# Second mixer of a two-layer decoder step: one output tile summed early, output weights loaded early, two norm tiles turned together

## The chip, the cores and the metric

The kernel runs on one NeuronCore of a Trainium2 chip. The metric is the device time of one execution in microseconds (us). Three runs of the kernel before took 1325.39, 1329.2 and 1329.25 us, the median is 1329.2. Engines are called TensorE (PE; its weight loads are listed apart as PEld), VectorE (DVE), ScalarE (ACT), GpSimd (POOL) and SyncE (SP, which issues most of the DMA transfers). Each runs its own program in order and waits on semaphores.

## The reference

A decoder trunk of two layers runs one step for 512 prompt tokens and 8 sample tokens that share all weights (width 1024, all in float32). Layer 0 is an mLSTM mixer and is not touched here. Layer 1 is the second mixer:

```
x1   = layer 0 (mixer, memory attention, output projection, norm, experts, norm)
k,v  = x1 @ w_kv                         # six heads, two key maps of 64, values of 128
q,mq = x1 @ w_in_b
p    = softmax(q1.k1) - lam * softmax(q2.k2)      # prompt: causal; samples: 2048 paged keys and their own
tok  = rms_norm(p @ v) * g * (1 - lam_init)       # six heads of 128
mem  = softmax(mq . mem_k) @ mem_v                # four heads of 64, prompt and samples
x2   = layer_norm(alpha * x1 + concat(tok, mem) @ w_out)
y    = layer_norm(alpha * x2 + experts(x2))       # 16 experts in 4 groups, 2 chosen per token
```

## The kernel before, in words

Tokens lie in five tiles: four prompt tiles of 128 rows and one tile with the 8 sample rows; `ORDER` (line 71) takes the sample tile first. `CAT` [128, 8, 520] holds the mixer's result with features on the partitions: slices 0 to 5 are the six heads, 6 and 7 the four memory heads, columns 0 to 511 the prompt and 512 to 519 the samples. There are eight accumulation banks `PB`.

**The second mixer (lines 1689 to 2545)** is one block. TensorE's work is written as a list `items` (line 1776): units of the projection (16 matmuls each, four units for each 256 columns of weights), then 24 turns, then the tail. A turn handles one head and one query tile of the prompt: "weights" turns the softmax weights, "values" multiplies them with the values. Between turns stand the last projection units. A second list, `stream` (line 1794), holds the samples' work in pieces: keys of 32 groups of pages, values of 32, and for the samples' memory attention the scores (`cms`), turning (`cmt`), product with the memory values (`cmv`) and the last step (`cmf`), each for samples 0 to 3 and 4 to 7. A planner (lines 1818 to 1851) walks over the items with assumed costs and landing times and puts each piece ahead of an item (`before[k]`); all engines follow this one order. For the memory values it assumes a landing as for any page.

After the 24th turn come: the memory scores of heads 0 and 1 (`mem_scores`, line 2159), ScalarE's square root for the norm of all six heads (line 2348), VectorE's scaling of a head (line 2533), its turn on TensorE ("post", line 2221) and ScalarE's copy into CAT (line 2353), head by head. The pieces `cmv` and `cmf` stand between these. Then four memory heads: "mem" turns the softmax weights (and scores head n+1), "memv" multiplies them with the memory values; ScalarE copies the result to CAT (line 2361) and the next head's scores wait for that copy.

**Places in memory.** Pages of past keys and values go through four places `PGS` of 12 KB per partition at offset 0; load n goes to place n % 4. The samples' memory keys (loads 64, 65) and memory values (loads 66, 67) are the last four loads. Projection weights lie in `W2`, four places of 8 KB from 49152 on. The output weights `WOUT0` (two halves of 16 KB, offset 16384) lie over the pages. SP's order of loads is `plan` (line 1868): each page load follows the piece that uses its place's former content; the last entry, ("out", 0) (lines 1876, 1957), waits until all pages, memory scores and memory products are through, and then loads both halves. POOL writes k and v of the layer out once all projection units have been emptied (line 1964).

**The output projection and norm** is `output_and_norm(l)` (line 1032), called for both layers. For each tile i of `ORDER`, TensorE sums over eight slices of CAT into two banks of 512 columns (line 1071; the sample tile with line 1075), banks 0, 1 for even i and 2, 3 for odd i; from the third tile on it first waits until VectorE has emptied these banks two tiles ago. VectorE adds the residual (1130, 1135) and norms; the norm's parameters are loaded at the start of the block (line 1046). TensorE turns tile i-1 behind tile i (`transpose_tile`, line 972). Logits of the router follow, and then routing and experts. SP loads the first experts' weights here: experts 0 and 3, and after the projection 1 and 2, since places 1 and 2 of that ring lie over the output weights.

Of the kernel before, what the change touches and what calls it, by code (L numbers as in the profile page):

```python
# [21 lines left out]
P = 128  # L22
# [108 lines left out]
def build(nc, I, O, stop=None):  # L131
    ctx = ExitStack()
    with ctx:
# [31 lines left out]
        WOUT0 = at("WOUT0", 16384, [P, 2, KC, 512])  # L165
        PB = [ctx.enter_context(nc.psum_tensor(f"bank{i}", [P, 512], F32)) for i in range(8)]
# [858 lines left out]

        mem1_w, mem1_x, mem1_ready, mem1_out, mem1_kept = (sem(n) for n in ("mem1_w", "mem1_x", "mem1_ready", "mem1_out", "mem1_kept"))
# [4 lines left out]
        def output_and_norm(l):  # L1031

            with ExitStack() as st:
# [6 lines left out]
                def w_out(c):  # L1040
                    return WOUT0[:, c, :, :]
                with nc.Block() as block:
                    @block.sync
                    def _(sp):
                        for c, name in enumerate(("ln_mix_g", "ln_mix_b")):
                            sp.dma_start(GB[:, c, :], I[name][l:l + 1, :].broadcast_to([P, D])).then_inc(ln_in, 16)
                        for e in (0, 3):
                            load_w13(sp, l, e, e)
# [8 lines left out]
                        for e in (1, 2):  # L1057
                            load_w13(sp, l, e, e)

                    @block.tensor  # L1060
                    def _(pe):
                        pe.wait_ge(wout_in, 32 * (l + 1))
                        for i in range(NT + 1):
                            if i < NT:
# [3 lines left out]
                                for c in range(2):  # L1068
                                    for k in range(KC):
                                        if t < PT:  # L1070
                                            last = nc.tensor.matmul(PB[2 * (i % 2) + c][:, :], CAT[:, k, t * P:(t + 1) * P],  # L1071
                                                                    w_out(c)[:, k, :], start=(k == 0), stop=(k == KC - 1))
                                            continue
                                        for j in range(4):
                                            last = nc.tensor.matmul(PB[2 * (i % 2) + c][32 * j:32 * j + NB, 0:P], CAT[:, k, SEQ:TOK],
                                                                    w_out(c)[:, k, j * P:(j + 1) * P], start=(k == 0), stop=(k == KC - 1))
# [43 lines left out]
                    def _(dve):  # L1120
# [4 lines left out]
                        for i, t in enumerate(ORDER):  # L1125
                            dve.wait_ge(mm_ready, m0 + i + 1)
                            r = rows(t)
                            for c in range(2):
                                if t < PT:
                                    last = nc.vector.scalar_tensor_tensor(X[:, t, 512 * c:512 * c + 512], X[:, t, 512 * c:512 * c + 512],  # L1130
                                                                          ALPHA, PB[2 * (i % 2) + c][:, :], ALU.mult, ALU.add)
                                    continue
                                for j in range(4):
                                    x = X[0:NB, t, 512 * c + j * P:512 * c + (j + 1) * P]
                                    last = nc.vector.scalar_tensor_tensor(x, x, ALPHA, PB[2 * (i % 2) + c][32 * j:32 * j + NB, 0:P], ALU.mult, ALU.add)
# [638 lines left out]

# [15 lines left out]
        cost = {"tile": 3.6, "unit": 3.6, "weights": 2.0, "values": 1.4, "post": 2.0, "mem": 3.0, "memv": 3.5}  # L1791
# [26 lines left out]
        for kind, n in items:  # L1818
            mine = []
            while at_stream < len(stream):  # L1820
# [9 lines left out]
                else:  # L1830
# [9 lines left out]
                    if due > now and (kind != "post" or stream.index(("pf", 1)) <= at_stream):  # L1840
# [17 lines left out]
        for k, (kind, n) in enumerate(items):  # L1858
            for piece in before[k]:
                if piece[0] in ("own", "pt"):  # L1860
                    piece_after[piece] = on_bank.get(3)
                    on_bank[3] = piece
            if kind in ("tile", "unit"):
# [5 lines left out]
        for (kind, n), mine in zip(items + [("end", 0)], before):  # L1869
            for piece in mine:  # L1870
                load = load_of(piece)
                if load is not None and piece[-1 if piece[0] == "k" else 0] in (1, "v") and load + 4 < NLOAD:
# [3 lines left out]
        plan.append(("out", 0))  # L1876
# [4 lines left out]
        page_count = [[0, 0, 0, 0]]  # L1881
        for n in range(NLOAD):
            row = list(page_count[-1])
            row[n % 4] += 16 if n >= 4 * PAGES else 64
# [9 lines left out]
        def page_slot(n):  # L1894
            return PGS[:, n % 4, :]
# [8 lines left out]
        def head_rows(hh):  # L1904
            return slice(DM * (hh % 2), DM * (hh % 2) + DM)

# [4 lines left out]
        with nc.Block() as block:  # L1911
            @block.sync
            def _(sp):
# [10 lines left out]
                def load(n):  # L1924
                    if n >= 4 * PAGES:
                        q, g = divmod(n - 4 * PAGES, 2)
                        sp.wait_ge(*place_free(n - 4))
                        sp.dma_start(page_slot(n)[:, 0:4 * MT * NMEM].rearrange("p (b m n) -> p b m n", b=4, m=MT),
                                     I[("cmK", "cmV")[q]][1][:, 4 * g:4 * g + 4, :, :]).then_inc(page_in[n % 4], 16)
# [19 lines left out]
                for what, n in plan:  # L1949
# [714 lines left out]
```

## Time and profile before

| | us |
|---|---|
| three runs | 1325.39, 1329.2, 1329.25 |
| the profiled execution | 1322.12 |
| its span | 1320.3 |
| TensorE, busy in matmuls | 1101.7 (83%) |
| VectorE, busy | 395.9 (30%) |
| ScalarE, busy | 259.8 (20%) |

Times in the rows below are in us from the start of the span. In a timeline a row gives the start, the duration from the first to the last of the merged instructions, engine, line, operation, what is written from what, shapes and count; brackets tell how long the engine had been idle before it and what released it.
### The profile page before, as it was taken

The numbers are of one execution on the slowest core, as the hardware profiler recorded it, in microseconds if no ns is written. First come the engines' busy times: TensorE is split into PE (matmuls) and PEld (weight loads), VectorE is DVE, ScalarE is ACT, GpSimd is POOL, SyncE is SP. The second block draws the span as 40 slices with busy tenths as digits, with TensorE's granted clock in tenths as the row PEclk, the third lists the DMA queues.
The fourth block names the chain that finished last, engine by engine and source line by source line (L and its number), as shares of the span: only waits on it lengthen the run. The fifth ranks groups of instructions, "written<-read, shape, count | busy, mean of one in ns | idle before, by whom it ended". The sixth has DMA issues, their size and how long they took to land. (4 is left out here: it accounts for less than half of the span.)

```text
span 1320.3 us, 22081 instructions
## 1 busy us (share of the span) xinstructions
PE 1101.7 (83%) x8836; PEld 689.5 (52%) x8836; DVE 395.9 (30%) x1034; ACT 259.8 (20%) x686; POOL 57.7 (4%) x75
## 2 busy tenths in 40 slices
PE   7899999968994999917999888998876993699860
PEld 5688888854454333306887755554543442233210
DVE  2132223333534111136010023344333336011118
ACT  2122222113011111133110022223342101111014
POOL 4000000000002000030000000000000002000012
PEclk9999999979998899968999889999877997799885
DMA  9944442155626999999999955999623704899934
GB/s 335 407 151 120 120 120 81 45 172 227 272 103 246 343 400 410 339 337 319 356 351 351 340 178 186 351 358 353 251 106 119 287 0 186 312 374 374 420 127 187
DMA packets 131414, 333.91 MB, mean 253 GB/s; under 512 B 9951, under 2 KB 67472, under 8 KB 121710
## 3 DMA queue, kind: packets, MB, share of 16 engines
q1 hardware_dynamic: 115630, 274.98, 57.8%
q0 software_dynamic: 9200, 34.39, 6.6%
q10 hardware_dynamic: 6480, 23.10, 4.5%
q8 instruction: 71, 1.16, 0.3%
q14 instruction: 33, 0.27, 0.1%
HBM read 288.25 MB, written 44.19 MB: 252 GB/s over the span
## 5 line engine op out<-in xcount | busy, mean ns | idle before, releaser
L1359 PE MATMUL bank<-W,XT 128*32 128x512 f32 x1408 | 160.9, 610 | 6.3 <-DMA W<-in_w13f 3.9
L2141 PE MATMUL bank<-XT,W 128*128 128x260 f32 x448 | 113.1, 409 | 4.7 <-DVE CAT L2399 3.2
L1071 PE MATMUL bank<-WOUT,CAT 128*128 128x512 f32 x256 | 111.6, 594 | 0.0
L2141 PEld LDWEIGHTS bank<-XT,W 128*128 128x128 f32 x448 | 88.5, 203 | 27.6 <-issue 8.2
L1359 PEld LDWEIGHTS bank<-W,XT 128*32 128x32 f32 x1408 | 44.9, 113 | 106.8 <-issue 103.2
L485 PE MATMUL bank<-XT,WH 128*128 128x260 f32 x448 | 100.0, 384 | 0.0
L485 PEld LDWEIGHTS bank<-XT,WH 128*128 128x128 f32 x448 | 84.5, 190 | 13.3
L485 PE MATMUL bank<-WH,XT 128*128 128x256 f32 x384 | 84.0, 379 | 0.0
L1381 PE MATMUL bank<-WD,GT 128*32 128x512 f32 x704 | 80.0, 595 | 1.6 <-DVE GT L1455 1.6
L1071 PEld LDWEIGHTS bank<-WOUT,CAT 128*128 128x128 f32 x256 | 48.0, 190 | 57.9 <-issue 57.8
L485 PEld LDWEIGHTS bank<-WH,XT 128*128 128x128 f32 x384 | 72.5, 190 | 10.0 <-issue 0.4
L1348 PE MATMUL bank<-C,CAT 128*128 128x128 f32 x176 | 25.8, 293 | 42.0 <-DMA CAT<-XS 42.0
L1447 DVE TENSOR_TENSOR XT<-bank,XT 128x256 f32<-128x256 f32 x22 | 9.3, 424 | 161.0 <-ACT XT L1422 161.0
L1992 PE MATMUL bank<-PGS,QD 128*32 128x128 f32 x1536 | 48.6, 279 | 6.1 <-DMA PGS<-in_KP 6.1
L1348 PEld LDWEIGHTS bank<-C,CAT 128*128 128x128 f32 x176 | 20.3, 148 | 59.2 <-DMA CAT<-XS 42.5
L2081 PE MATMUL bank<-PGS,CAT 128*32 128x384 f32 x512 | 47.3, 491 | 4.2 <-DMA PGS<-in_VP 4.2
L1992 PEld LDWEIGHTS bank<-PGS,QD 128*32 128x32 f32 x1536 | 41.5, 112 | 14.1 <-issue 12.6
L2141 PE MATMUL bank<-WV,XT 128*128 128x256 f32 x192 | 45.8, 394 | 1.7 <-ACT XT L987 1.7
L1381 PEld LDWEIGHTS bank<-WD,GT 128*32 128x32 f32 x704 | 20.8, 109 | 45.7 <-issue 43.7
L1209 POOL DMA_INDIRECT XS<-X,SLU x20 | 19.0, 949 | 524.8 <-DVE SLU L1292 519.3
L2141 PEld LDWEIGHTS bank<-WV,XT 128*128 128x128 f32 x192 | 36.8, 196 | 8.0 <-ACT XT L987 1.8
L1422 ACT ACTIVATE XT<-bank 128x256 f32<-128x256 f32 x22 | 8.5, 385 | 157.9 <-PE bank L1359 157.9
(401 smaller groups left out, 1275.5 us busy)
## 6 DMA issues: line engine op xcount, KB each, us to landing
W<-in_w13f SPq DMA_DIRECT2D x32, 2048.0 KB, 12.7
PGS<-in_KP SPq DMA_DIRECT2D x128, 384.0 KB, 5.2
PGS<-in_VP SPq DMA_DIRECT2D x128, 384.0 KB, 5.2
WD<-in_w2f SPq DMA_DIRECT2D x32, 1024.0 KB, 13.6
WH<-in_w_a SPq DMA_DIRECT2D x13, 1024.0 KB, 11.1
CAT<-XS ACTq DMA_DIRECT2D x22, 512.0 KB, 10.0
XS<-CAT POOLq DMA_DIRECT2D x19, 512.0 KB, 15.5
WOUT<-in_w_out SPq DMA_DIRECT2D x4, 2048.0 KB, 13.1
```

What stands on the lines that cost most here:

```text
L485: last = nc.tensor.matmul(PB[u["bank"]][:, 0:u["w"]], u["lhsT"](w, k), u["rhs"](w, k), start=(k == 0), stop=(k == KC - 1))
L1071: last = nc.tensor.matmul(PB[2 * (i % 2) + c][:, :], CAT[:, k, t * P:(t + 1) * P], w_out(c)[:, k, :], start=(k == 0), stop=(k == KC - 1))
L1209: nc.gpsimd.indirect_dma_start(XS, bass.IndirectOffsetOnAxis(ap=SLU[0:rows(t), q, t:t + 1], axis=0), X[0:rows(t), t, :], None).then_inc(xs ...
L1348: last = nc.tensor.transpose(PB[k // 4][:, (k % 4) * P:(k % 4 + 1) * P], XG[:, g % 3, k * P:(k + 1) * P], ident)
L1359: last = nc.tensor.matmul(PB[2 + g % 2][32 * j:32 * j + 32, :], XGT[:, g % 2, k, 32 * j:32 * j + 32], W13[:, LANES[l][g][j] % WRING, k, :] ...
L1381: last = nc.tensor.matmul(PB[5 + c][32 * j:32 * j + 32, :], GT[:, g % 2, k, 32 * j:32 * j + 32], WD2[:, LANES[l][g][j] % WRING, k, c * 512 ...
L1422: nc.scalar.activation(SIL[:, g % 2, :], PB[2 + g % 2][:, 0:FE], ACT.Silu).then_inc(s_ready, 1)
L1447: nc.vector.tensor_tensor(GA[:, g % 2, :], PB[2 + g % 2][:, FE:2 * FE], SIL[:, g % 2, :], ALU.mult).then_inc(g_ready, 1)
L1992: last = nc.tensor.matmul(bank[32 * j:32 * j + 32, q * P:(q + 1) * P], QD[:, i, 4 * g + j, :], page[:, j, i, :], start=(i == 0), stop=(i = ...
L2081: last = nc.tensor.matmul(PB[6 + c][32 * j:32 * j + 32, 0:384], weight, v, start=(p == 0), stop=(p == PAGES))
L2141: last = nc.tensor.matmul(PB[u["bank"]][0:u["m"], 0:u["w"]], u["lhsT"](w, k), u["rhs"](w, k), start=(k == 0), stop=(k == KC - 1))
```

## The change

Four edits, all for layer 1 (the output projection of layer 0 is as before):

1. **One tile's output summed early.** New items ("part", h), h = 0 to 5, multiply slice h of CAT for prompt tile 0 with the output weights into banks 6 and 7. Parts 0 and 1 stand behind the first memory head, 2 ahead of the second head's product, 3 behind it, 4 and 5 likewise with the third head. In the output projection this tile adds only slices 6 and 7. The first part waits for the samples' memory attention to leave the banks (`cf_done`) and for the output weights.
2. **Output weights loaded early.** They get two places of their own: the first half lies over the first two projection places (49152) and waits for the last projection unit, the second half (32768) lies over page places 2 and 3 and waits for all pages of values. The memory values then can't use places 2 and 3; they go to 0 and 1, behind the memory keys, wait for the memory scores that read these (`ss_ready`), and stand behind the output weights in SP's order.
3. **Four heads turned early.** The norm's square root is split: heads 0 to 3 behind turn 16, heads 4 and 5 at the end. VectorE scales heads 0 to 3 at turns 17 to 20, and their turns on TensorE stand behind turns 18 to 21, in bank 3. With these items in the list the planner places some pieces elsewhere: the sum of squares (`sq`) stands ahead of a projection unit that it stood behind, the first `cmv` stands ahead of the values of the last turn, the second ahead of the last head's turn, `cmf` ahead of "mem" 0 and "memv" 0.
4. **Two tiles turned together.** In `output_and_norm(1)` nothing is turned behind the second tile; the sample tile and prompt tile 0 are turned behind the third. The third tile takes banks 0 and 1 as before. Experts 0 and 1 are loaded first, 2 and 3 after the projection.

```diff
+        WOUT1 = [at(f"WOUT1{c}", offset, [P, KC, 512]) for c, offset in enumerate((49152, 32768))]
...
+                def out_bank(i, c):
+                    return PB[6 + c] if l == 1 and i == 1 else PB[2 * (i % 2) + c]
...
-                                    for k in range(KC):
+                                    for k in range(H if l == 1 and i == 1 else 0, KC):
...
-                            if 0 < i < NT:
-                                transpose_tile(nc, pe, ORDER[i - 1], n0 + i - 1)
+                            for j in {1: (), 2: (0, 1)}.get(i, (i - 1,)) if l in SHORT else (i - 1,):
+                                if 0 <= j < NT - 1:
+                                    transpose_tile(nc, pe, ORDER[j], n0 + j)
...
+            if n - 18 in range(POSTS):
+                items.append(("post", n - 18))
...
-        items += [("post", h) for h in range(H)]
+        items += [("post", h) for h in range(POSTS, H)]
         for hh in range(HM):
             items += [("mem", hh), ("memv", hh)]
+            if hh == 0:
+                items += [("part", 0), ("part", 1)]
+            if 0 < hh < 3:
+                items.insert(-1, ("part", 2 * hh))
+                items.append(("part", 2 * hh + 1))
...
-        plan.append(("out", 0))
+        plan += [("out", 0), ("out", 1), ("page", 4 * PAGES + 2), ("page", 4 * PAGES + 3)]
...
+            return n % 4 if n < 4 * PAGES else n % 2
...
-                        sp.wait_ge(*place_free(n - 4))
+                        sp.wait_ge(*(place_free(n - 4) if q == 0 else (ss_ready, 3 + g)))
...
-                        sp.wait_ge(page_used, 4 * PAGES)
-                        sp.wait_ge(ss_ready, 4)
-                        sp.wait_ge(so_ready, 4)
-                        for c in range(2):
-                            sp.dma_start(WOUT0[:, c, :, :], I["w_out"][1][:, :, c * 512:(c + 1) * 512]).then_inc(wout_in, 16)
+                        if n == 0:
+                            sp.wait_ge(proj_done, units[nu - 1]["n"] + 1)
+                        else:
+                            sp.wait_ge(page_used, 4 * PAGES)
+                        sp.dma_start(WOUT1[n][:, :, :], I["w_out"][1][:, :, n * 512:(n + 1) * 512]).then_inc(wout_in, 16)
...
+                    elif kind == "part":
+                        if n == 0:
+                            pe.wait_ge(cf_done, 2)
+                            pe.wait_ge(wout_in, 64)
+                        pe.wait_ge(ot_out, n + 1)
+                        for c in range(2):
+                            nc.tensor.matmul(PB[6 + c][:, :], CAT[:, n, 0:P], WOUT1[c][:, n, :], start=(n == 0), stop=False)
...
-                        if n == len(turns) - 1:
+                        if n in (16, len(turns) - 1):
                             act.wait_ge(eps_ready, 1)
                             act.wait_ge(do_out, n + 1)
-                            nc.scalar.activation(SS[:, 1, :, :], SS[:, 0, :, :], ACT.Sqrt, scale=1.0 / P, bias=EPSC[:, 0:1]).then_inc(rms_sd, 1)
+                            heads = slice(0, POSTS) if n == 16 else slice(POSTS, H)
+                            nc.scalar.activation(SS[:, 1, heads, :], SS[:, 0, heads, :], ACT.Sqrt, scale=1.0 / P, bias=EPSC[:, 0:1]).then_inc(rms_sd, 1)
...
+                        if n == 17:
+                            dve.wait_ge(rms_sd, 1)
+                            link(nc.vector.reciprocal(SS[:, 2, 0:POSTS, :], SS[:, 1, 0:POSTS, :]))
+                        if n - 17 in range(POSTS):
+                            scaled(n - 17)
```

`scaled(h)` is VectorE's scaling of one head, as it stood under "post" before.

## Rows read from the trace of the kernel before

**Rows 1.** The page, its chain that ended last.
```profile
issue 12%; DVE 2%; DMA 0%; POOL 0%; POOLq 0%; ACT 0%; DVEq 0%
```
**Rows 2.** Table of stretches: length, busy (instructions) of PE, PEld, DVE, ACT, POOL; clock; DMA.
```profile
973.20:996.60 23.40, 15.06 (x84) 10.39 (x84) 10.52 (x30) 11.19 (x28) 0.00 (x0) 0.61 0.47 161
996.60:1027.60 31.00, 21.10 (x64) 9.68 (x64) 8.41 (x22) 8.40 (x24) 0.00 (x0) 0.80 0.15 54
1027.60:1089.00 61.40, 61.17 (x280) 29.94 (x281) 23.02 (x39) 4.92 (x11) 0.00 (x0) 1.00 0.38 154
```
**Rows 3.** Groups by line and form, TensorE, 1031 to 1089.5.
```profile
L1071 PE MATMUL bank<-WOUT,CAT 128*128 128x512 f32 x128 | 55.8, 594 | 0.0
```
**Rows 4.** Timeline of the output projection.
```profile
1031.44 14.00 PE L1071 MATMUL bank<-WOUT,CAT 128*128 128x512 f32 x32
...
1033.65 2.34 DVE L1135 SCALAR_TENSOR_TENSOR X<-X,bank 8x128 f32<-8x128 f32 x8 [5.72 <-DMA GBM<-in_ln_mix_b]
```
**Rows 5.** Timeline of the memory heads, TensorE.
```profile
1003.52 1.96 PE L2167 MATMUL bank<-MEMKT,MQ 64*128 64x256 f32 x8 [0.77 <-ACT CAT L2361]
...
1009.52 3.42 PE L2245 MATMUL bank<-PMT,MEMV 128*64 128x512 f32 x4 [3.01 <-ACT PMT L2358]
...
1024.96 1.93 PE L2245 MATMUL bank<-PMT,MEMV 128*64 128x512 f32 x4 [0.78 <-DVE PMT L2542]
```
**Rows 6.** One microsecond of the second head's product; columns as in rows 2.
```profile
1010.00:1011.00 1.00, 1.00 (x2) 0.23 (x1) 0.37 (x2) 0.00 (x0) 0.00 (x0) 0.50 0.02 8
```
**Rows 7.** Timeline from the last turn's values to the first memory head, TensorE.
```profile
973.19 0.71 PE L2215 MATMUL bank<-VN,WT 128*128 128x128 f32 x4 [0.26 <-ACT WT L2338]
...
980.06 1.12 PE L2228 MATMUL bank<-C,Q 128*128 128x128 f32 x4 [3.26 <-DVE Q L2533]
981.11 1.94 PE L2056 MATMUL bank<-PGS,PST 128*32 128x256 f32 x16
984.32 1.12 PE L2228 MATMUL bank<-C,Q 128*128 128x128 f32 x4 [1.28 <-DVE Q L2533]
...
993.82 1.97 PE L2228 MATMUL bank<-C,Q 128*128 128x128 f32 x8 [0.86 <-DVE Q L2533]
996.66 1.94 PE L2240 MATMUL bank<-C,PM 128*128 128x128 f32 x8 [0.87 <-ACT CAT L2353]
```
**Rows 8.** Timeline of turns 16 to 21, single rows.
```profile
925.89 0.69 ACT L2297 ACTIVATE PW<-bank,MD 128x512 f32<-128x512 f32 x1
...
927.56 0.49 PE L2215 MATMUL bank<-VN,WT 128*128 128x128 f32 x2
...
944.63 0.90 PE L2207 MATMUL bank<-C,PW 128*128 128x128 f32 x3 [1.17 <-DVE PW L2522]
...
953.90 1.28 ACT L2282 ACT_TABLE_LOAD   x1
...
957.74 0.55 PE L2207 MATMUL bank<-C,PW 128*128 128x128 f32 x2 [3.39 <-DVE PW L2522]
...
960.21 6.01 PE L2141 MATMUL bank<-XT,W 128*128 128x260 f32 x16
```
**Rows 9.** DMA of 930 to 945: queue (packets, MB, share of engines); issues (to landing).
```profile
q1 hardware_dynamic: 1233, 5.86, 97.6%
...
PGS<-in_cmV SPq DMA_DIRECT2D x2, 1024.0 KB, 7.7
```
**Rows 10.** Line 1961, the output weights' transfers: issue durations, starts, landing.
```profile
L1961 SPq DMA_DIRECT2D WOUT<-in_w_out x2: 569/616/664, 987.4 to 988.0; - x2
...
DMA to landing us min/median/max: 8.9/12.3/15.7
```
**Rows 11.** DMA of 986 to 1003, SP's queue.
```profile
q1 hardware_dynamic: 2076, 4.19, 73.1%
```
**Rows 12.** DMA of 965 to 985, POOL's queue and its longest large write.
```profile
q0 software_dynamic: 448, 3.20, 39.1%
...
out_v<-VN POOLq DMA_DIRECT2D x1, 1536.0 KB, 8.7
```

More of the change, by code:

```diff
@@ L1046, in _ @@
                             sp.dma_start(GB[:, c, :], I[name][l:l + 1, :].broadcast_to([P, D])).then_inc(ln_in, 16)
-                        for e in (0, 3):
+                        for e in ((0, 3), (0, 1))[l]:
                             load_w13(sp, l, e, e)
@@ L1056, in _ @@
                                 sp.dma_start(WM1[:, c, :, :], I["w_mem_kv"][1][:, :, 256 * c:256 * c + 256]).then_inc(mem1_w, 16)
-                        for e in (1, 2):
+                        for e in ((1, 2), (2, 3))[l]:
                             load_w13(sp, l, e, e)
@@ L1068, in _ @@
                                 for c in range(2):
-                                    for k in range(KC):
+                                    for k in range(H if l == 1 and i == 1 else 0, KC):
                                         if t < PT:
-                                            last = nc.tensor.matmul(PB[2 * (i % 2) + c][:, :], CAT[:, k, t * P:(t + 1) * P],
+                                            last = nc.tensor.matmul(out_bank(i, c)[:, :], CAT[:, k, t * P:(t + 1) * P],
                                                                     w_out(c)[:, k, :], start=(k == 0), stop=(k == KC - 1))
@@ L1786, in build @@
                     items.append(("values", n))
+            if n - 18 in range(POSTS):
+                items.append(("post", n - 18))
         assert at_unit == nu
-        items += [("post", h) for h in range(H)]
+        items += [("post", h) for h in range(POSTS, H)]
         for hh in range(HM):
             items += [("mem", hh), ("memv", hh)]
-        cost = {"tile": 3.6, "unit": 3.6, "weights": 2.0, "values": 1.4, "post": 2.0, "mem": 3.0, "memv": 3.5}
+            if hh == 0:
[3 more added lines that the diff above has]
+                items.append(("part", 2 * hh + 1))
+        cost = {"tile": 3.6, "unit": 3.6, "weights": 2.0, "values": 1.4, "post": 2.0, "mem": 3.0, "memv": 3.5, "part": 1.8}
         stream = [("k", g, p, half) for g in range(2) for p in range(PAGES) for half in range(2)]
@@ L1819, in build @@
             mine = []
+            assert kind != "part" or at_stream == len(stream)
             while at_stream < len(stream):
@@ L1839, in build @@
                     due = max(landing[load] if load is not None else 0.0, last_at + lags.get(piece[0], 0.0))
-                    if due > now and (kind != "post" or stream.index(("pf", 1)) <= at_stream):
+                    if due > now and (kind != "post" or n < POSTS or stream.index(("pf", 1)) <= at_stream):
                         break
@@ L1862, in build @@
                     on_bank[3] = piece
+            if kind == "post" and n < POSTS:
+                piece_after[kind, n] = on_bank.get(3)
+                on_bank[3] = (kind, n)
             if kind in ("tile", "unit"):
@@ L1871, in build @@
                 load = load_of(piece)
-                if load is not None and piece[-1 if piece[0] == "k" else 0] in (1, "v") and load + 4 < NLOAD:
+                if load is not None and piece[-1 if piece[0] == "k" else 0] in (1, "v") and load + 4 < 4 * PAGES + 2:
                     plan.append(("page", load + 4))
@@ L1881, in build, with place_of @@
         page_count = [[0, 0, 0, 0]]
+        def place_of(n):
+            return n % 4 if n < 4 * PAGES else n % 2
         for n in range(NLOAD):
             row = list(page_count[-1])
-            row[n % 4] += 16 if n >= 4 * PAGES else 64
+            row[place_of(n)] += 16 if n >= 4 * PAGES else 64
             page_count.append(row)
@@ L1894, in page_slot @@
         def page_slot(n):
-            return PGS[:, n % 4, :]
+            return PGS[:, place_of(n), :]
         def place_free(n):
@@ L2222, in _ @@
                         pe.wait_ge(on_ready, n + 1)
-                        if n >= 2:
-                            pe.wait_ge(ot_out, n - 1)
+                        if n < POSTS:
+                            bank_free(piece_after[kind, n])
                         else:
-                            pe.wait_ge(do_out, len(turns) - 1 + n)
+                            pe.wait_ge(do_out, len(turns) - 1 + n % 2)
                         for i in range(PT):
-                            last = nc.tensor.transpose(PB[4 + n % 2][:, i * P:(i + 1) * P], tokens_of(n)[:, i, :], ident)
+                            last = nc.tensor.transpose(post_bank(n)[:, i * P:(i + 1) * P], tokens_of(n)[:, i, :], ident)
                         last.then_inc(ot_ready, 1)
@@ L2352, in _ @@
                         act.wait_ge(ot_ready, n + 1)
-                        nc.scalar.activation(CAT[:, n, 0:SEQ], PB[4 + n % 2][:, :], ACT.Copy, scale=SMALL[:, 10:11]).then_inc(ot_out, 1)
+                        nc.scalar.activation(CAT[:, n, 0:SEQ], post_bank(n)[:, :], ACT.Copy, scale=SMALL[:, 10:11]).then_inc(ot_out, 1)
                     elif kind == "mem":
```

30 lines of the change are left out of this document (20 added, 10 removed).

## The prediction

> **What bounds the kernel now.** I read the page first: the span is 1320.3 us in an execution of 1322.12, and the chain that ended last names almost no work [rows 1]. Program order on each engine holds this kernel together, so the change has to be costed from the timeline of its own stretch. Nothing before the output of turn 16 (about 924 us) is touched, and nothing after the last tile of the second output projection (1089 us) changes its length.
>
> The table of stretches comes next [rows 2]. From the last turn's values to the first memory head (973.2 to 996.6) and through the memory heads (996.6 to 1027.6) TensorE is busy 15.1 of 23.4 us and 21.1 of 31.0 us, at a mean granted clock of 0.61 and 0.80; no engine is full and the end is set by hand-overs. In the output projection (1027.6 to 1089.0) TensorE is busy 61.2 of 61.4 us at clock 1.00: there it is the bound. The change takes matmuls out of the full stretch and puts them, and some other work, into the loose ones.
>
> **The change, part by part.** *Output projection.* 128 matmuls of 512 columns take 55.8 us, 0.436 each [rows 3]. Tile 0 keeps 8 of its 32 (the last two of eight slices of CAT): 24 x 0.436 = 10.5 us leave. Tile 1 now takes the banks that the sample tile used, so it waits for VectorE to empty them. VectorE starts there when the norm's parameters land, 1033.65, and is through at 1035.99 [rows 4]. TensorE would be ready about 1035.0 (tile 0 starts at 1031.44, and 8 x 0.436 = 3.5): 1.0 us waited. The turns of the sample tile and of tile 0 now stand together behind tile 1, as many as before, and both tiles are normed by then. So -9.5, between -10.5 (no wait) and -8 (parameters that land later).
>
> *Six partial sums among the memory heads.* Each is 4 matmuls, 1.74 us at the full clock. The sums behind the second and third head's turns (2 and 4) fall into a gap of 3.01 us in which TensorE waits for ScalarE [rows 5]: nothing. Sums 0 and 1 stand in a gap of 0.77 us: +2.7. Sum 3 stands in the other gap of 0.77: +1.0. Sum 5 stands where TensorE had no gap: +1.7. Against this, the head's product takes 3.42 us after the 3 us gap and 1.93 where TensorE had worked before it [rows 5]; behind such a gap the granted clock is 0.50, the lower level of 1.2 GHz [rows 6]. With the gap filled I count two products at 1.93, -3.0. Net +2.4; if nothing stayed fast it would be +5.4 and more, if the first product gained too, +0.9.
>
> *Heads 0 to 3 turned inside the turns.* They leave the tail. Before, 973.19 (last values) to 996.66 (first memory head) is 23.5 us [rows 7]. What stays is the way to the first turned head (980.06 - 973.19 = 6.9), one head with one product of the memory values behind it (984.32 - 980.06 = 4.3), and the last step (996.66 - 993.82 = 2.8): 14.0, with 0.5 for scores that now start at a low clock 14.5. So -9.0.
> Inside the turns they cost little on TensorE. Head 0 stands in a full stretch, +0.65 (half of the cold 1.12); head 1 falls into a wait of 1.17 us on VectorE, nothing; head 2 and the moved sum of squares about +0.4, since that sum's square root now runs beside a projection unit [rows 8]. The early square root for heads 0 to 3, though, makes ScalarE load a table twice, 1.28 each, and take a root, with its hand-over some 0.5. It stands behind the values of turn 16, ahead of the exponentials at 925.89, and TensorE's values of turn 17 (927.56) wait for what follows these: +3.1, with no cover. The one such root in the trace, at 953.90, ends in a TensorE wait of 3.39 us [rows 8]. The last projection unit (it ended at 966.2) ends 4.2 us later, about 970.4. Bounds: 0, if the turns had slack that I don't see, and +8, if the stall drops the clock.
>
> *The output weights early, the memory values late.* This decides. Before, the memory values' two transfers were issued between 930 and 945 [rows 9] and used from 981 on [rows 7]. The change gives their two page places to the output weights and sends them, on SP's queue, behind both 2 MB output-weight transfers, of which the first waits for the last projection unit. So at 970.4 begin: 4.19 MB of output weights, then 1 MB of memory values for samples 0 to 3, then 1 MB for the rest. POOL writes out k and v (3.2 MB) from the same moment, because it waits for the same units. And the new order of the work puts the product on those values *ahead of* the last turn's values, in TensorE's program and in VectorE's. Everything that is left queues behind it: memory scores, the last two heads, all memory heads.
> When do they land? The output weights' two transfers, issued at 987.4 and 988.0, landed after 8.9 and 15.7 us [rows 10]: one behind the other, not side by side. They kept the 16 engines busy 73.1% of 17 us = 12.4 us [rows 11]; POOL's writes 39.1% of 20 us = 7.8 us, landing 8.7 us after issue with nothing beside them [rows 12]; 1 MB of memory values moves in some 2.6 us, by the 5.86 MB that this queue moved in 97.6% of 15 us [rows 9]. With 1.3 from the issue to the first bytes (my estimate: 8.7 us of landing less 7.8 of work leave about 1), 1.3 + 12.4 + 7.8 + 2.6 = 24 us. Lower bound, if POOL's writes cost the loads nothing: 15.7 + 0.6 (the second weights' issue) + 2.6 = 18.9. Upper: 18.9 + 7.8 = 26.7. I take 24, as all three streams showed full engines when alone.
> The Trainium skill, DMA: Bandwidth & Descriptors, section Queues, rings and completion order, says that an engine takes turns between the queue rows that have work, packet by packet. By that POOL's writes, whose packets are larger, finish first and the landing stays at 24; if the loads went first it would be 18.9. No row here has both queues full at once.
> TensorE reaches that product about 7.8 us after the last unit, waits some 16, and then needs 1.9 for it at half clock [rows 7]. The last turn's values, 7.0 us after the last unit before, come 25.9 after: +18.9.
>
> **Sum.** +4.2 + 18.9 - 9.0 + 2.4 - 9.5 = +7.0 us on the profiled 1322.1. The three runs (1325.39 to 1329.25, median 1329.2) lie 3 to 7 above it; on their mean, 1327.9, that gives 1335. About 0.3%, 4 us, is what a measurement of this kernel can tell from no change.
>
> **Rivals.**
> *A, the loads overlap the writes.* The values land 18.9 us after the last unit: +7.0 - 5.1 = +1.9; with the last two units of the turns at full clock, about -1. For: the writes go out while the loads come in, and no row shows the two together. Against: each alone already fills the engines. 1327 to 1330, within the bound.
> *B, faster.* The queue's transfers share the engines instead of following each other, so 1 MB of values issued 3 us after the last unit lands 8 to 12 us after it and meets TensorE about on arrival. The term of +18.9 is 12 to 16 smaller, the sum is -9 to -5: 1319 to 1323. It decides from a landing at 13 us on. For: the weights move in small packets, the values need not be cut alike. Against: the one-after-the-other landing of [rows 10].
> *C, the sums don't hide.* After the long wait TensorE is at half clock; parts at 0.87 a matmul cost 3.5 us each, those in the 3 us gaps stick out too, and the stall at turn 17 makes the next units as slow as the one at 960.21 (6.0 us [rows 8]). Then the heads give back +6 to +8 and the turns +2 to +4: 1342 to 1346. The matmuls would have been moved without being hidden: the change doing little of what it says.
>
> **Chances.** Forecast 0.45, A 0.25, B 0.13, C 0.17. Slower by over 0.3%: 0.45 + 0.17 = 0.62; within: 0.25; faster: 0.13. The range, 1322 to 1343, takes in A, the bounds of the landing (from 18.9 to 26.7, -5.1 to +2.7), the upper end of B and the lower end of C.
>
> **What would show it.** After: a TensorE wait of 10 us or more on the memory values' page places just ahead of the last turn's values; output weights landing before them; ScalarE's extra table loads at about 926 and a TensorE wait behind them; the turns of heads 4 and 5 alone behind the last turn; sums of 1.7 us between the memory heads, with their products at 1.9; the output projection near 52 us. If the wait for the values is under 5 us, my largest term is wrong and the change is faster; if the projection doesn't shrink by 8, the second one is.

## The result, and the profile after

Over 20 runs of each, the changed kernel takes 1336.9 us (1329.4 to 1348.9) against 1325.6 (1317.0 to 1332.4) before: ratio 1.0106, 95% interval 1.0084 to 1.0128. It is slower by 11.3 us, where the forecast had +7.0. Ratios leave out runs that lay over 1.5% above the fastest run of their kernel; times are medians of all runs. The profiled execution has a span of 1335.0 us; its chain names as little work as the one of [rows 1]:

```profile
issue 11%; DVE 2%; DMA 0%; ACT 0%; POOLq 0%; DVEq 0%
```

So here too the stretches have to be read. Their table for the kernel after, TensorE alone (length, busy with instructions, granted clock, DMA share, GB/s), from the values of turn 16 to the router's logits, beside [rows 2]:

```profile
926.00:974.40 48.40, 41.89 (x215) 0.75 0.27 96
974.40:1002.90 28.50, 8.43 (x72) 0.62 0.90 333
1002.90:1017.70 14.80, 10.82 (x53) 0.58 0.00 0
1017.70:1049.20 31.50, 26.77 (x92) 1.00 0.00 1
1049.20:1105.00 55.80, 52.12 (x264) 1.00 0.43 170
```

The reader is to see the second line: TensorE works 8.4 of 28.5 us while the DMA engines are 90% busy. Its cause stands in the timeline (SPq and POOL rows are issues, with the time that the issue itself took):

```profile
974.63 1.27 SPq L1992 DMA_DIRECT2D WOUT<-in_w_out  x2
975.67 0.59 POOL L1999 DMA_DIRECT2D out_k<-K  x1 [390.97 <-DVE MQ L2489]
976.25 0.80 POOL L2000 DMA_DIRECT2D out_v<-VN  x1
977.11 13.41 SPq L1959 DMA_DIRECT2D PGS<-in_cmV  x2
...
983.31 0.63 PE L2240 MATMUL bank<-C,PW 128*128 128x128 f32 x2
1001.04 1.94 PE L2089 MATMUL bank<-PGS,PST 128*32 128x256 f32 x16 [17.10 <-DMA PGS<-in_cmV]
1002.91 1.23 PE L2248 MATMUL bank<-VN,WT 128*128 128x128 f32 x4
```

Output weights, POOL's writes and memory values all start when the last projection unit ends (974.4). The product on the memory values stands ahead of the last turn's values (1002.91) and waits 17.10 us. The four transfers, with the median time from issue to landing (965 to 1003 us):

```profile
WOUT<-in_w_out SPq DMA_DIRECT2D x2, 2048.0 KB, 20.8
PGS<-in_cmV SPq DMA_DIRECT2D x2, 1024.0 KB, 19.6
out_k<-K POOLq DMA_DIRECT2D x1, 1560.0 KB, 12.1
out_v<-VN POOLq DMA_DIRECT2D x1, 1536.0 KB, 15.3
```

Alone, the weights had landed after 8.9 and 15.7 [rows 10] and `out_v` after 8.7 [rows 12]: here the first half of the weights landed after 18.5 us and the second after 23.2. Each stream slows the other.

The other place where time was lost is the output projection. ScalarE and VectorE there, and TensorE's waits:

```profile
1055.65 2.35 DVE L1144 SCALAR_TENSOR_TENSOR X<-X,bank 8x128 f32<-8x128 f32 x8 [6.33 <-DMA GBM<-in_ln_mix_b]
1058.05 14.00 PE L1078 MATMUL bank<-WOUT,CAT 128*128 128x512 f32 x32 [1.51 <-DVE X L1144]
1072.67 0.28 ACT L988 ACTIVATE XT<-bank 128x32 f32<-128x32 f32 x2 [12.81 <-PE bank L980]
1072.84 0.29 ACT L971 ACTIVATE LNSM<-LNSM 128x1 f32<-128x1 f32 x1
1073.24 0.16 DVE L965 RECIPROCAL LNSM<-LNSM 128x1 f32<-128x1 f32 x1 [6.70 <-ACT LNSM L971]
1074.78 1.09 PE L980 MATMUL bank<-C,X 128*128 128x128 f32 x8 [2.14 <-DVE X L966]
```

TensorE's wait of 1.51 us goes back to the norm's parameters, which landed late, and its wait of 2.14 us to ScalarE. VectorE had tile 0 ready for its deviation at 1065.2, but ScalarE took it at 1072.84: in its program the copy-out of the sample tile's turn (1072.67) comes first, and that turn now stands behind tile 1's 14 us of matmuls.

Every run was read by the same five stretches, in its profiled execution. **Turns**: start of turn 16's values to the end of the last projection unit. **Values**: from there to the last turn's last values. **Tail**: to the first memory head. **Heads**: to the output projection. **Output**: to the router's first logits (in g1 the six sums count here). They are differences of starts in the timeline.

| kernel | turns | values | tail | heads | output | sum |
|---|---|---|---|---|---|---|
| before | 41.8 | 7.1 | 23.5 | 31.2 | 62.2 | 165.7 |
| after | 48.5 | 28.5 | 14.8 | 31.5 | 55.8 | 179.1 |
| e1 values first | 48.1 | 15.4 | 15.2 | 35.3 | 55.8 | 169.9 |
| e2 writes late | 44.3 | 19.7 | 15.2 | 33.8 | 57.9 | 171.0 |
| e3 product late | 44.3 | 8.9 | 27.5 | 31.5 | 56.1 | 168.2 |
| e4 no early turns | 40.4 | 7.1 | 33.8 | 34.0 | 57.4 | 172.7 |
| f1 values early | 44.3 | 9.3 | 12.5 | 35.3 | 56.0 | 157.4 |
| f2 norm order | 44.3 | 29.1 | 12.5 | 34.1 | 51.8 | 171.8 |
| f3 both mended | 44.3 | 9.3 | 12.6 | 35.2 | 51.8 | 153.1 |
| f4 mended, no early turns | 41.8 | 7.1 | 23.5 | 33.8 | 51.8 | 158.0 |
| g1 sums last | 44.1 | 9.3 | 12.6 | 32.7 | 62.7 | 161.4 |
| g2 root behind copy | 41.7 | 9.3 | 12.5 | 31.5 | 51.8 | 146.9 |
| h1 (f3 again) | 44.3 | 9.3 | 12.5 | 35.2 | 51.8 | 153.2 |
| h2 (g2 again) | 45.1 | 9.3 | 12.4 | 35.3 | 51.8 | 154.0 |

In this pair of executions the change costs 13.3 us: +6.7 + 21.4 - 8.7 + 0.3 - 6.4. The work upstream of turn 16 differed by up to 12 us between executions (its values begin between 918.6 and 930.8), so ratios and this table are read side by side.

### The profile page after: what moved, and what is told of

The parts are those of the page before. It is cut to its first block and busy times, and to the rows that moved or that the text cites. A ratio compares the mean times of both kernels' runs of the same rounds, so it can differ in the third digit from the quotient of the medians.

```text
span 1335.0 us, 22085 instructions
## 1 busy us (share of the span) xinstructions
PE 1105.2 (83%) x8836; PEld 692.1 (52%) x8836; DVE 396.4 (30%) x1035; ACT 262.4 (20%) x689; POOL 56.4 (4%) x75
## 5 line engine op out<-in xcount | busy, mean ns | idle before, releaser
L2174 PE MATMUL bank<-XT,W 128*128 128x260 f32 x448 | 118.4, 423 | 4.7 <-DVE CAT L2441 3.2
L2174 PEld LDWEIGHTS bank<-XT,W 128*128 128x128 f32 x448 | 92.1, 211 | 29.0 <-issue 7.9
L1078 PE MATMUL bank<-WOUT,CAT 128*128 128x512 f32 x232 | 101.3, 594 | 1.5 <-DVE X L1144 1.5
L1368 PEld LDWEIGHTS bank<-W,XT 128*32 128x32 f32 x1408 | 45.1, 112 | 106.4 <-issue 102.7
L486 PEld LDWEIGHTS bank<-XT,WH 128*128 128x128 f32 x448 | 84.5, 190 | 13.3
L1078 PEld LDWEIGHTS bank<-WOUT,CAT 128*128 128x128 f32 x232 | 43.4, 190 | 54.5 <-issue 52.1
L2023 PEld LDWEIGHTS bank<-PGS,QD 128*32 128x32 f32 x1536 | 40.4, 110 | 11.8 <-issue 9.5
L1218 POOL DMA_INDIRECT XS<-X,SLU x20 | 18.9, 946 | 530.8 <-DVE SLU L1301 525.3
## 6 DMA issues: line engine op xcount, KB each, us to landing
XS<-CAT POOLq DMA_DIRECT2D x19, 512.0 KB, 15.3
```

Source lines behind the costliest of these rows:

```text
L486: last = nc.tensor.matmul(PB[u["bank"]][:, 0:u["w"]], u["lhsT"](w, k), u["rhs"](w, k), start=(k == 0), stop=(k == KC - 1))
L1078: last = nc.tensor.matmul(out_bank(i, c)[:, :], CAT[:, k, t * P:(t + 1) * P], w_out(c)[:, k, :], start=(k == 0), stop=(k == KC - 1))
L1218: nc.gpsimd.indirect_dma_start(XS, bass.IndirectOffsetOnAxis(ap=SLU[0:rows(t), q, t:t + 1], axis=0), X[0:rows(t), t, :], None).then_inc(xs ...
L1368: last = nc.tensor.matmul(PB[2 + g % 2][32 * j:32 * j + 32, :], XGT[:, g % 2, k, 32 * j:32 * j + 32], W13[:, LANES[l][g][j] % WRING, k, :] ...
L2023: last = nc.tensor.matmul(bank[32 * j:32 * j + 32, q * P:(q + 1) * P], QD[:, i, 4 * g + j, :], page[:, j, i, :], start=(i == 0), stop=(i = ...
L2174: last = nc.tensor.matmul(PB[u["bank"]][0:u["m"], 0:u["w"]], u["lhsT"](w, k), u["rhs"](w, k), start=(k == 0), stop=(k == KC - 1))
```

## The experiments

Each edit is made on the changed kernel unless f3 is named; all ratios are to the kernel before, over five rounds.

**e1.** SP sends both memory-value transfers ahead of the output weights.

```diff
-plan += [("out", 0), ("out", 1), ("page", 4 * PAGES + 2), ("page", 4 * PAGES + 3)]
+plan += [("page", 4 * PAGES + 2), ("page", 4 * PAGES + 3), ("out", 0), ("out", 1)]
```

> The change with SP's order turned round: both memory-value transfers ahead of the two output-weight transfers, nothing else. Theory L (the wait is the values' place behind 4.19 MB on SP's queue): the values share the engines with POOL's writes alone, land 9 to 12 us after the last projection unit in place of 26.4, TensorE's wait of 17.1 us falls to 1 to 5, and the kernel is 12 to 16 us faster than the change: 0.997 to 1.002 of the kernel before. Theory P (only the product's place in the order costs, whenever the values land): no more than 4 us faster than the change, about 1.008. The weights then land some 26 to 30 us after the last unit, about when the first partial sum wants them; a wait of up to 4 us there belongs to theory L.

Measured: 1327.4 us, ratio 0.9993 (0.9955 to 1.0031; the medians of all runs give 1.0026). The timeline of e1, its wait:

```profile
985.88 1.93 PE L2089 MATMUL bank<-PGS,PST 128*32 128x256 f32 x16 [5.18 <-DMA PGS<-in_cmV]
```

The wait shrinks from 17.10 to 5.18 and the product starts 13.6 us after the last unit instead of 26.6. The sum falls by 9.2, where 12 to 16 were expected: the 13.0 gained there are partly given back in the heads (35.3 for 31.5; see g2). The queue's order is most of the loss. The values still come too late: the places that they use come free only with the memory-key scores, so they were issued 2.7 us after the last unit, and they landed 10.8 us later, beside POOL's writes ([rows 9] had 7.7).

**e2.** POOL's writes of k and v wait for the second memory product, so nothing shares the engines with the loads.

```diff
+pool.wait_ge(so_ready, 4)
 pool.wait_ge(proj_act, evac["act"])
```

> The change with POOL's writes of k and v held back until both products with the memory values are through; SP's order as in the change. Theory L with engines that share (the forecast's 24 us): the landing moves from 26.4 us after the last unit to 17 to 19, the wait from 17.1 to 8 to 10, 7 to 9 us faster than the change, 1.003 to 1.006 of the kernel before. Rival A (loads and writes overlap at no cost): landing and wait as in the change, 1.010.

Measured: 1330.6 us, ratio 1.0049 (1.0026 to 1.0072). The wait in e2's timeline, and two transfers of its window from 965 to 1003 us:

```profile
980.96 1.94 PE L2090 MATMUL bank<-PGS,PST 128*32 128x256 f32 x16 [9.48 <-DMA PGS<-in_cmV]
```

```profile
PGS<-in_cmV SPq DMA_DIRECT2D x2, 1024.0 KB, 14.9
out_v<-VN POOLq DMA_DIRECT2D x1, 1536.0 KB, 8.7
```

With the writes out of the way the product starts 17.9 us after the last unit, 8.7 earlier, and `out_v` takes its 8.7 again. So 3.2 MB of writes put about what they last (7.8 us of full engines, [rows 12]) on the loads: here the two streams added up instead of overlapping. This refutes rival A, and the bound of 18.9 that it stood on was a good one for loads alone.

**e3.** The planner holds the product back until the last turn's values are done; the transfers stay as they are.

```diff
+if piece[0] == "cmv" and items.index(("post", POSTS)) > len(before):
+    break
```

> The change with the first product on the memory values behind the last turn's values and the memory scores instead of ahead of them; loads as in the change. Theory L: the values land at the same moment, so a wait stays, but the last turn's values, the memory scores and their softmax (some 7 us) now run in it: 5 to 8 us faster than the change, 1.004 to 1.007, and the wait in front of the product is 8 to 12 us. Theory P: the wait is gone, 12 us or more faster.

Measured: 1331.4 us, ratio 1.0041 (1.0006 to 1.0075). Timeline of e3:

```profile
978.80 0.71 PE L2250 MATMUL bank<-VN,WT 128*128 128x128 f32 x4 [0.47 <-ACT WT L2380]
...
997.27 1.93 PE L2091 MATMUL bank<-PGS,PST 128*32 128x256 f32 x16 [14.87 <-DMA PGS<-in_cmV]
```

The last turn no longer queues behind the wait (values 8.9 us after the last unit), yet the wait stands, 14.87 us, a step later. The landing (product at 27.3 us after the last unit) is the cost, and the place of the product in the program only decides what can be done meanwhile: values and tail together are 36.3 us, against 43.3 after. The wait is longer than the 8 to 12 us expected. The sum falls by 10.8, of which 4.2 lie in the turns, which the edit doesn't touch.

**e4.** No head is turned early, and one root serves all heads; weights, values and sums stay as changed.

```diff
-POSTS = 4
+POSTS = 0
...
-if n in (16, len(turns) - 1):
+if n == len(turns) - 1:
```

> The change without its third edit: all six heads are scaled and turned in the tail, one square root, the planner's order as in the kernel before (first product behind head 0). Early sums, early weights, late values and the pair of turns stay. Theory L and R (the early root costs 3 us at turn 17 and lowers the clock of the units behind it): the last projection unit ends some 6 us earlier than in the change, the values still land 26 us behind it, the product then stands in the tail with some 14 us of tail behind it: 7 to 11 us faster than the change, 1.002 to 1.006. If the early turns are the net gain that the prediction gave them (-9.0 + 4.2) with nothing else hidden, it is 5 us slower than the change, 1.014.

Measured: 1334.5 us, ratio 1.0088 (1.0057 to 1.0119), from the change's 1.0106 not to be told apart. In the table the turns give back 8.1 us (some 4 of it by the clock: other runs with the early root show 44.3), and values and tail are 40.9 instead of 43.3: the heads' turns, all in the tail again, are mostly hidden behind the same wait (11.54 us in this run). The expected 7 to 11 us did not come: the sum falls by 6.4, and some 4 of that are the clock. So under the late values the early turns had nothing to gain.

**f1.** Back on the changed kernel: the memory values are loaded early into places free by then, the first half in the third page place, the second in the unused thirds of the first two; one half of the output weights goes early in their stead.

```diff
-plan += [("out", 0), ("out", 1), ("page", 4 * PAGES + 2), ("page", 4 * PAGES + 3)]
+plan += [("out", 1), ("out", 0)]
...
+if n == NLOAD - 1:
+    sp.dma_start(PGS[:, 0:2, 2048:3072], I["cmV"][1][:, 4:8, :, :].rearrange("p (h b) m n -> p h (b m n)", h=2)).then_inc(cmv_in, 16)
```

> Memory values loaded early into places that are already free (first half in the third page place, second half in the unused thirds of the first two), with the early output weights kept as in the change. Theory 'late values': the 17.1 us wait in front of the second memory product goes to under 1 us, the stretch from the values of turn 16 to the router logits falls from 179.1 us to 161 to 163, the ratio to the kernel before is 0.995 to 1.000. Rival 'next in line': another arrival (the output weights, the sample's factors) ends the same stretch a few us later, and only 9 to 11 us come back, as when the loads were put first: stretch 168 to 170, ratio 0.999 to 1.003.

Measured: 1318.5 us, ratio 0.9959 (0.9926 to 0.9992). In f1's timeline the product waits for nothing:

```profile
975.57 0.38 PE L2253 MATMUL bank<-C,PW 128*128 128x128 f32 x2
975.88 1.07 PE L2102 MATMUL bank<-PGS,PST 128*32 128x256 f32 x16
976.88 0.71 PE L2261 MATMUL bank<-VN,WT 128*128 128x128 f32 x4
```

The sum falls by 21.7 us, more than expected: values -19.2, tail -2.3, turns -4.2 (the clock behind the early root, below), heads +3.8. It is the late values that made the change slow: with their loads rearranged it is faster than the kernel before. No next arrival took the wait's place; half of the output weights is still sent behind the last unit, and the first sum (995.71) doesn't wait for it.

**f2.** On the changed kernel: ScalarE takes tile 0's deviation ahead of the sample tile's copy-out, and the norm's parameters are loaded before the projection's block.

```diff
 for i, t in enumerate(ORDER):
-    deviation_step(nc, act, t, n0 + i, LNS)
+    if not (l in SHORT and i == 1):
+        deviation_step(nc, act, t, n0 + i, LNS)
+    if l in SHORT and i == 0:
+        deviation_step(nc, act, ORDER[1], n0 + 1, LNS)
...
+sp.wait_ge(cf_done, 2)
+for c, name in enumerate(("ln_mix_g", "ln_mix_b")):
+    sp.dma_start(GB1[:, c, :], I[name][1:2, :].broadcast_to([P, D])).then_inc(ln_in, 16)
```

> On the changed kernel, ScalarE takes the first tile's deviation ahead of the sample tile's copy-out, and the norm's parameters are loaded before the output projection begins instead of in it. Theory 'ScalarE's order': VectorE's wait of 6.70 us for the deviation and TensorE's two waits (1.51 and 2.14 us) go, the output projection falls from 55.8 us to 51 to 53, and the time is 3 to 5 us under the changed kernel (ratio 1.006 to 1.009). Rival 'covered': the first tile's norm is not what the router waits for, the projection stays at 55 to 56 us and the ratio at 1.010.

Measured: 1332.2 us, ratio 1.0047 (1.0011 to 1.0082). Timeline of f2:

```profile
1042.23 17.43 PE L1078 MATMUL bank<-WOUT,CAT 128*128 128x512 f32 x40
...
1053.38 0.16 DVE L965 RECIPROCAL LNSM<-LNSM 128x1 f32<-128x1 f32 x1
```

All 40 matmul instructions of the first two tiles run in one piece, the reciprocal waits for nobody, and the output stretch is 51.8 us, 4.0 less. That is ScalarE's order and the late parameters together; the two were not tried apart. By TensorE's waits in the kernel after, 2.14 and 1.51 us, each has a share.

**f3.** f1 and f2 together.

> The two edits above together: early memory values and the norm's order and parameters. If the terms add: stretch from the values of turn 16 to the router logits 157 to 160 us, ratio 0.991 to 0.997, under both kernels. If they share a cover (the clock falls in a gap that closes or opens): no better than the early values alone, 161 to 163 us.

Measured: 1312.7 us, ratio 0.9925 (0.9898 to 0.9952); run again beside h2, 0.9858 (0.9819 to 0.9897). The terms add: 179.1 - 21.7 (f1's sum) - 4.0 (f2's output) = 153.4, measured 153.1; 157 to 160 was expected, before f1 was known to give more. This version beats both kernels. Its two ratios, 0.7% apart, come from one kernel on two chips, and their intervals don't meet: ratios taken on different chips can't be compared more closely than that, and between them the traces decide.

**f4.** f3 with e4's edit.

> As the run before, with all heads turned behind the last turn and one root (the partial sums of the output still among the memory heads). Theory 'early turns pay once nothing waits behind them': with the memory values there, the four turns put back cost some 6 to 9 us in the tail and give back 5 to 8 us of turns (the root's wait of 3.05 us and the lower clock behind it): within 3 us of the run before, on either side. Rival 'early turns are the loss': 4 us or more faster than the run before. Rival 'early turns are the gain': 4 us or more slower.

Measured: 1318.5 us, ratio 0.9947 (0.9914 to 0.9981). Turns and values are 4.7 us shorter than f3's, the tail 10.9 longer, the heads 1.4 shorter: 4.9 us slower in all, so the rival 'early turns are the gain' came true in the traces. The times show the same sign, with overlapping intervals, and don't settle it. The same part that gained nothing under the wait (e4) gains once the wait is gone.

**g1.** f3 with the six sums behind the last memory head.

```diff
-    if hh == 0:
-        items += [("part", 0), ("part", 1)]
-    if 0 < hh < 3:
-        items.insert(-1, ("part", 2 * hh))
-        items.append(("part", 2 * hh + 1))
+items += [("part", n) for n in range(6)]
```

> Early memory values and the norm's edits as in the run f3, with one thing undone: the first tile's twelve products with the output weights stand behind the last memory head instead of among the heads. Theory 'hidden sums' (the prediction's +2.4 beside -14): the heads stretch falls from 35.2 us to 31 to 33, the products then cost their 11 to 12 us behind it, and the run is 8 to 10 us slower than f3 (ratio about 0.999 to 1.001). Rival C (the sums do not hide): the heads stretch falls by 8 us or more and the run is within 4 us of f3.

Measured: 1320.4 us, ratio 0.9962 (0.9930 to 0.9994). Table of stretches of g1, columns as above: the heads, then the sums.

```profile
988.10:1020.80 32.70, 25.08 (x69) 0.66 0.09 33
1020.80:1031.60 10.80, 10.53 (x25) 1.00 0.00 0
```

The sums cost 10.9 us by themselves and shorten the heads by 2.5 when they leave: 8.3 of 10.9 were hidden, in these two executions. The whole stretch is 8.3 us longer, as expected; the ratio lies under the expected 0.999 to 1.001. The heads without the sums run at clock 0.66. The half of rival C that says the sums don't hide falls.

**g2.** f3 with ScalarE's early root behind the weight copy of turn 17.

```diff
+if n == 17:
+    act.wait_ge(eps_ready, 1)
+    act.wait_ge(do_out, 17)
+    nc.scalar.activation(SS[:, 1, 0:POSTS, :], SS[:, 0, 0:POSTS, :], ACT.Sqrt, scale=1.0 / P, bias=EPSC[:, 0:1]).then_inc(rms_sd, 1)
...
-if n in (16, len(turns) - 1):
+if n == len(turns) - 1:
```

> As f3, with the early root on ScalarE moved behind the weight copy of turn 17, for which TensorE waited 3.06 us. Theory 'ScalarE's order': that wait falls under 1 us, the last projection unit ends 41.8 to 43 us after the values of turn 16 begin (f3: 44.3), and the stretch to the router logits falls from 153.1 to 150.5 to 152 us (too little for the times to show alone). Rival 'the wait moves': turn 18's exponentials are late by the same 3 us, TensorE waits for turn 18's weights instead, and the stretch stays at 153.

Measured: 1305.7 us, ratio 0.9852 (0.9798 to 0.9907). Timeline of g2:

```profile
927.71 0.49 PE L2268 MATMUL bank<-VN,WT 128*128 128x128 f32 x2
...
931.80 0.66 PE L2260 MATMUL bank<-C,PW 128*128 128x128 f32 x4 [2.17 <-DVE PW L2592]
```

The 3.05 us wait is gone, 2.17 come back a step later, and the turns take 41.7 us, as before the change. But the sum falls by 6.2, of which 3.6 lie in the heads, which the edit doesn't touch. The table of stretches for the first 10 to 14 us of the heads, f3 and then g2:

```profile
988.20:1002.00 13.80, 13.66 (x40) 0.70 0.23 77
```

```profile
987.90:998.10 10.20, 9.72 (x40) 1.00 0.28 104
```

The same 40 instructions at clock 0.70 and 1.00. Whether the edit or the execution did it, the last pair was to tell.

**h1, h2.** The kernels of f3 and g2 again, side by side.

> The kernel of f3 again, beside the next one on the same chip, to tell whether g2's gain is its edit's or the execution's. Either way: stretch from the values of turn 16 to the router logits 149 to 154 us; with the first memory head's product at half clock again (3.7 us) 153, with it at full clock (1.9 us) about 149.5.

> The kernel of g2 again. Theory 'the edit sets it': 146 to 148 us for the stretch again, and the ratio to the kernel before 0.4 to 0.8% under that of h1. Rival 'the clock's levels fall differently in each execution': the last projection unit is again 2.6 us earlier, but the heads stretch takes either 31.5 or 35 us, whatever the kernel, and the times differ by 0.2% (2.6 us), which these runs cannot tell apart.

Measured: h1 1307.6 us, ratio 0.9858 (0.9819 to 0.9897); h2 1316.0 us, ratio 0.9895 (0.9838 to 0.9953). Timeline of h2:

```profile
932.56 0.49 PE L2268 MATMUL bank<-VN,WT 128*128 128x128 f32 x2
...
940.55 5.15 PE L2194 MATMUL bank<-XT,W 128*128 128x260 f32 x16
...
998.82 3.68 PE L2305 MATMUL bank<-PMT,MEMV 128*64 128x512 f32 x4
```

The wait at turn 17 is gone again, but a unit (3.77 at the full clock) takes 5.15 and the first product 3.68 (1.93), and the heads 35.3. So the edit doesn't set the heads' 31.5 or 35: one kernel shows both. g2 and h2 ran on different chips, so the execution and the chip aren't told apart. What the root's place is worth (2.6 us of turns in g2) isn't settled by these times, in which h2 is slower than h1.

## Why the prediction was right

The sign, and the reason for it, were right: a wait for late memory values costs more than the other parts give.

*Values, predicted +18.9, measured +21.4.* The product was put 24 us behind the last unit and came at 26.6; the model (output weights, POOL's writes, then the first values, one behind the other) is what e1 and e2 show piece by piece. Both parts of the sum were a little small: the loads alone (1.3 + 12.4 + 2.6 = 16.3) took 17.9 in e2, and the writes (7.8) put 8.7 on them. The upper bound of 26.7 is so close because its loads (18.9) are too long by about what its writes are too short.

The prediction weighed a rule of the Trainium skill here (DMA: Bandwidth & Descriptors, section Queues, rings and completion order): an engine alternates between the rows with work, packet by packet. The trace agrees with what the prediction drew from it, the writes first: they were done at 976.25 + 15.3 = 991.6, ahead of every load (the first at 993.1), and slower than alone; e2 takes them away and the landing falls by 8.7. That the turns go by packets no run here shows. Rival B had to land by 13 us; only e1's exchanged order came near.

*Tail, predicted -9.0, measured -8.7*, at clock 0.58; with that stretch at a higher clock (f2) it is -11.0. That the number fits is partly luck. The way to the first turned head was put at 7.4 us, with 0.5 for a low clock, and took 9.0, mainly because the memory scores ran longer; the last step was put at 2.8 and took 1.5. The scores in the kernel before, and after:

```profile
973.84 2.96 PE L2167 MATMUL bank<-MEMKT,MQ 64*128 64x256 f32 x16
```

```profile
1004.06 5.65 PE L2200 MATMUL bank<-MEMKT,MQ 64*128 64x256 f32 x16
```

*Heads, predicted +2.4, measured +0.3.* The sums cost 2.5 in g1's comparison, close to the +2.4 and inside the bounds of +0.9 and +5.4. The profiled execution ran the whole stretch at clock 1.00; in the twelve executions with the sums in place it took 31.5 to 35.3, half of them 34.0 or less. Against the one trace of the kernel before, their median is +2.9.

*Turns, predicted +4.2, measured +6.7.* The root's stall was right to the tenth (+3.1; 3.05). Timeline of the kernel after:

```profile
927.76 1.28 ACT L2389 ACT_TABLE_LOAD   x1
929.06 0.31 ACT L2389 ACTIVATE SS<-SS,EPSC 128x16 f32<-128x16 f32 x1
929.38 1.28 ACT L2337 ACT_TABLE_LOAD   x1
...
932.35 0.49 PE L2248 MATMUL bank<-VN,WT 128*128 128x128 f32 x2 [3.05 <-ACT WT L2378]
...
938.70 6.26 PE L2174 MATMUL bank<-XT,W 128*128 128x260 f32 x16
```

The bound of +8 named what came on top, a fall of the clock behind the stall: this unit took 3.77 before and 6.26 here. But of the nine executions with that root, two (after and e1) show 48 us of turns and seven 44.1 to 44.3, +2.5. The trace shown happens to be one of the dear ones, and there the part of rival C that slows the units behind the stall did come. In the usual ones the lower clock behind the stall costs about 1.5 (f3), and the last unit gives 2.2 back, 3.77 us for 6.01; the prediction had neither in its +4.2. (Its +0.65 for head 0 should be 0.56, half of 1.12.)

*Output, predicted -9.5, measured -6.4.* Here a step failed: "both tiles are normed by then". It followed VectorE and forgot ScalarE, whose program takes the turn's copy-out before the next deviation, and TensorE waited 2.14 us for it; the other part is parameters landing 6.33 us into the block instead of where [rows 4] had them against the first tile's matmuls, as the bound of -8 allowed. By the prediction's own sign (a projection that doesn't shrink by 8) this term is wrong. f2 mends both: 51.8, that is -10.4.

The 6.3 us between +7.0 and the +13.3 of this pair are values 2.5, turns 2.5, output 3.1, tail 0.3, less 2.1 of the heads. By the medians the change costs 11.3; with the usual turns (+2.5) and heads (+2.9) in place of this execution's the terms come to +11.7. The absolute time came nearer (1335 forecast, 1336.9 measured) than the difference (+7.0, +11.3), and that is luck: the mean of three runs that it was added to, 1327.9, lies 2.3 us above the later median of twenty. Rival C's price doesn't follow from its terms either: heads of +6 to +8 in place of +2.4, and 2 to 4 more in the turns, give 1340 to 1345.

## What to carry to other kernels

When a buffer is given to something new, cost the transfer that lost its place: here 2 MB that had been loaded some 40 us ahead of their use went behind 4 MB of loads and beside 3 MB of writes, and unused parts of the same buffers would have held them (f1). When work is reordered on one engine, walk through every engine's program for the same items, since a small step (0.29 us of ScalarE) queued behind the moved one stops the rest. And test a part in the setting in which it is to work: in the traces the early turns gained nothing under the long wait and 4.9 us without it.

## What the runs showed that was not expected

The granted clock of one stretch differs between executions of one kernel with the same work (here on two chips): in g2 and h2 the first head's product took 1.93 and 3.68 us, a unit 3.77 and 5.15, and the sums are 146.9 and 154.0. A single trace can't settle a term of 4 us here; it took the nine and twelve executions above. What decides between the levels in these places stays open.

SP's issue of the two memory-value transfers took 13.41 us in all, behind 4 MB of its own loads and beside POOL's writes: the second was issued only at 987.9. In e2, behind the same 4 MB but without the writes, the two issues took 4.04 us. The issuing engine itself was held up, not the data alone; SP's next transfers, the norm's parameters, came only at 1049.17, so here it cost nothing that the trace shows.
